# Softmax attention of a streaming encoder: two heads of a pair in one unit of work, instead of one

## What was changed

A unit becomes one block of queries for both heads of a pair: 30 units a layer. Maxima, sums and reciprocals of two heads are two columns of one instruction; for the sample block (v4) the heads lie on partitions 0 to 63 and 64 to 127. `turn` becomes a plain matmul against an identity whose columns are scaled by the reciprocals of the sums (`scaled_id`, made by DVE in `invert`), so `take_out` is gone. `weigh` has the values stationary (64 columns) and the turned probabilities moving (128 columns); its output is feature-major and gathers in banks 4 and 5 for a whole pair, so the PE part of `outputs` is gone. The late mask becomes four more rows of keys and queries (100 instead of 96), loaded by two more DMAs. The sink becomes one more column of the scores. `project` is regrouped in six pieces, R K N E C V: the rotated parts of both heads' queries, keys, the other parts of the queries, the last 64 keys and values, the sum of the rotation (one matmul group for both heads, not one each), values. The head norm moves to u = 15, 16, 18, 19, now in the mla units. `by_itself` stands ahead of every `scores`, `turn` and `weigh`. DVE's loop becomes [`outputs`], [`project`], `bound(u+3)`, `invert(u+2)`, head norm. The output projection takes the tiles in the order 3, 4, 5, 6, 7, 0, 1, 2.

```diff
-UNITS, PAIR_UNITS, PROJECTIONS = 60, 10, 6
-HEAD_HI = 8
-UNIT_Q = (P, P, P, P, SAMPLE)
...
+PAIRS, VARIANTS = 6, 5
+HEAD_NORM, HEAD_HI = (15, 16, 18, 19), 21
+UNITS = PAIRS * VARIANTS
+PIECES = ("R", "K", "N", "E", "C", "V")
...
-    sp.dma_start(kT[0][64:96, PROMPT:PROMPT + PAST], krope_c[L]).then_inc(late_in.sem, 16)
-    sp.dma_start(kT[1][64:96, PROMPT:PROMPT + PAST], krope_c[L]).then_inc(late_in.sem, 16)
+    for a in range(2):
+        sp.dma_start(kT[64:96, a, PROMPT:PROMPT + PAST], krope_c[L]).then_inc(late_in.sem, 16)
+    sp.dma_start(kT[96:100, :, :], late_k_d).then_inc(late_in.sem, 16)
+    sp.dma_start(qT[96:100, :, :], late_q_d).then_inc(late_in.sem, 16)
     sp.dma_start(ukv_w[:, :, :], ukv[L]).then_inc(late_in.sem, 16)
...
 def softmax_exp(L, u):
...
-    act.activation(prob[0:nq, b, 0:nk], src, ACT.Exp, bias=stat[0:nq, b, 1:2],
-                   scale=SWA_SCALE if kind == "swa" else MLA_SCALE,
-                   accum_out=stat[0:nq, b, 2:3]) \
-       .then_inc(exp_done.sem if kind == "swa" else s_free[x % 2].sem, 1)
...
-        hd = pr + 3 * (v // 5)
-        act.activation(stat[0:nq, b, 3:4], par[0:nq, PAR["sink"] + hd:PAR["sink"] + hd + 1],
-                       ACT.Exp, bias=stat[0:nq, b, 1:2]).then_inc(sink_done.sem, 1)
...
+    for a in range(1 if v == 4 else 2):
+        if kind == "swa":
+            ins = act.activation(prob[:, b, a, 0:nk + 1], score[:, b, a, 0:nk + 1], ACT.Exp,
+                                 bias=stat[:, b, 2 + a:3 + a], scale=SWA_SCALE,
+                                 accum_out=stat[:, b, 4 + a:5 + a])
+            if a or v == 4:
+                ins.then_inc(exp_done.sem, 1)
+        elif v < 4:
+            act.activation(prob[:, b, a, 0:nk], s_pair(x)[:, a, 0:nk], ACT.Exp,
+                           bias=stat[:, b, 2 + a:3 + a], scale=MLA_SCALE,
+                           accum_out=stat[:, b, 4 + a:5 + a]).then_inc(s_free[x % 2].sem, 1)
+        else:
+            act.activation(flat[:, 0:nk], s_flat(x)[:, 0:nk], ACT.Exp, bias=stat[:, b, 2:3],
+                           scale=MLA_SCALE, accum_out=stat[:, b, 4:5]).then_inc(s_free[x % 2].sem, 2)
...
 def copy_t(L, u):
...
+    if v == 4:
+        act.activation(probT[0:64, u % 2, 1, 0:P], ps[0:64, 7, 0:P], ACT.Copy)
+        act.activation(probT[:, u % 2, 0, 0:P * (n - 1)], ps[:, 6, 0:P * (n - 1)], ACT.Copy) \
+           .then_inc(probT_ready.sem, 1)
+    else:
+        act.activation(probT[:, u % 2, :, 0:P * n], ps[:, 6:8, 0:P * n], ACT.Copy) \
+           .then_inc(probT_ready.sem, 1)
...
 def head_norm(L, u):
-    part = u / 2
...
-    if part in (0, 1):
-        dve.wait_ge(O_root.sem, O_root.at(L, u // 2 + 1))
-        dve.reciprocal(tmp[:, 2 + u // 2, :], tmp[:, 2 + u // 2, :]).then_inc(O_norm.sem, 1)
-    if part == 2:
+    if u in HEAD_NORM[0:2]:
+        j = HEAD_NORM.index(u)
...
 def bound(L, u):
...
-        dve.scalar_tensor_tensor(score[0:nq, b, 0:nk], dist[0:nq, k0:k0 + nk], -slope / SWA_SCALE,
-                                 src, ALU.mult, ALU.add).then_inc(scored.sem, 1)
-        dve.wait_ge(scored.sem, scored.at(L, u + 1))
-        dve.reduce_max(stat[0:nq, b, 0:1], score[0:nq, b, 0:nk], AX.X) \
-           .then_inc(s_free[x % 2].sem, 1)
-        dve.wait_ge(s_free[x % 2].sem, s_free[x % 2].at(L, x // 2 + 1))
-        dve.tensor_scalar(stat[0:nq, b, 1:2], stat[0:nq, b, 0:1], -SWA_SCALE,
-                          no_sink[0:nq, hd:hd + 1], ALU.mult, ALU.min).then_inc(bound_done.sem, 1)
-        return
...
+        for a in range(2):
...
+                dve.tensor_copy(score[rows, b, 0, nk:nk + 1], sink8[rows, hd:hd + 1])
+            else:
...
+                if a == 0:
+                    dve.tensor_copy(score[:, b, :, nk], sink8[:, pr:6:3])
+            slope = 2.0 ** (-8.0 * (hd + 1) / 6)
+            dve.scalar_tensor_tensor(score[rows, b, at, 0:nk], dist[rows, k0:k0 + nk],
+                                     -slope / SWA_SCALE, s_pair(x)[rows, a, 0:nk],
+                                     ALU.mult, ALU.add).then_inc(s_free[x % 2].sem, 1)
+        slot_wait(dve, L, x)
+        n, src = (1, score[:, b, 0, 0:nk + 1]) if v == 4 else (2, score[:, b, :, 0:nk + 1])
...
+        n, src = 2, s_pair(x)[:, :, 0:nk]
+    dve.reduce_max(stat[:, b, 0:n], src, AX.X).then_inc(scored.sem, 1)
     dve.wait_ge(scored.sem, scored.at(L, u + 1))
-    dve.tensor_scalar(stat[0:nq, b, 1:2], stat[0:nq, b, 0:1], -MLA_SCALE, None,
-                      ALU.mult).then_inc(bound_done.sem, 1)
+    dve.tensor_scalar(stat[:, b, 2:2 + n], stat[:, b, 0:n], -SWA_SCALE if kind == "swa" else -MLA_SCALE,
+                      None, ALU.mult).then_inc(bound_done.sem, 1)
 def invert(L, u):
...
+    dve.reciprocal(stat[:, b, 6:6 + n], stat[:, b, 4:4 + n]).then_inc(recip_done.sem, 1)
     if u >= 2:
-        dve.wait_ge(o_taken.sem, o_taken.at(L, u - 1))
-    if kind == "mla":
...
-    else:
...
-        dve.tensor_tensor(stat[0:nq, b, 3:4], stat[0:nq, b, 2:3], stat[0:nq, b, 3:4],
-                          ALU.add).then_inc(den_done.sem, 1)
-        dve.wait_ge(den_done.sem, den_done.at(L, u + 1))
-        dve.reciprocal(stat[0:nq, b, 4:5], stat[0:nq, b, 3:4]).then_inc(recip_done.sem, 1)
...
-def take_out(L, u):
...
+        dve.wait_ge(turned.sem, turned.at(L, u - 1))
     dve.wait_ge(recip_done.sem, recip_done.at(L, u + 1))
-    dve.tensor_scalar(o_tok[0:nq, (u // PAIR_UNITS) % 2, b, 64 * a:64 * a + 64],
-                      ps[0:nq, 6 + u % 2, 0:64],
-                      stat[0:nq, u % 2, 4:5], None, ALU.mult).then_inc(o_taken.sem, 1)
...
+    dve.tensor_tensor(scaled_id[:, b, 0:n, :], ident[:, :].unsqueeze(1).to_broadcast([P, n, P]),
+                      stat[:, b, 6:6 + n].unsqueeze(2).to_broadcast([P, n, P]), ALU.mult) \
+       .then_inc(id_ready.sem, 1)
+def outputs(L, pair):
+    dve.wait_ge(att_hi.sem, att_hi.at(L, pair + 1))
+    dve.tensor_tensor(hid_lo[:, out_tile(pair), :], out_flat,
+                      hid_hi[:, out_tile(pair), :].bitcast(F32), ALU.subtract).then_inc(att_lo.sem, 1)
 def attention(L):
     bound(L, 0)
...
     invert(L, 0)
+    invert(L, 1)
     bound(L, 2)
     for u in range(UNITS):
-        if u + 1 < UNITS:
-            invert(L, u + 1)
-        if u and u % PAIR_UNITS == 0:
-            outputs(L, u)
+        if u and u % VARIANTS == 0:
+            outputs(L, u // VARIANTS - 1)
         if opens_mla_pair(u + 3):
-            project(L, u + 3)
+            project(L, unit(u + 3)[1])
         if u + 3 < UNITS:
             bound(L, u + 3)
+        if u + 2 < UNITS:
+            invert(L, u + 2)
         head_norm(L, u)
-        take_out(L, u)
-    outputs(L, UNITS)
+    outputs(L, PAIRS - 1)
...
+def project(L, pr):
...
-    rot = x + 1
-    def query(x, a):
...
+    query(X["R", pr], slice(0, P))
+    x = X["K", pr]
     b0 = take_slot(L, x)
     for c in range(2):
         ins = pe.matmul(ps[:, b0 + c, :], wk, ckv[:, 512 * c:512 * c + 512], start=True, stop=True)
     ins.then_inc(s_made[x % 2].sem, 1)
...
+    query(X["N", pr], slice(P, 2 * P))
+    x = X["E", pr]
...
-    query(x + 1, 0)
-    x += 2
+    x = X["C", pr]
+    b0 = take_slot(L, x)
+    for c in range(2):
+        ins = pe.matmul(ps[:, b0 + c, 0:HALF], comb[:, 1, :], tq[:, c * HALF:(c + 1) * HALF],
+                        start=True, stop=True)
+    ins.then_inc(s_made[x % 2].sem, 1)
+    x = X["V", pr]
     b0 = take_slot(L, x)
...
     ins.then_inc(s_made[x % 2].sem, 1)
-    x += 1
-    query(x, 1)
-    for back in (0, 1):
-        pe.wait_ge(s_free[(x - back) % 2].sem, s_free[(x - back) % 2].at(L, (x - back) // 2 + 1))
...
 def scores(L, u):
...
     b0 = take_slot(L, x)
-    if b == 4 and kind == "swa":
...
-    out = ps[:, b0:b0 + 2, :].rearrange("p a n -> p (a n)")
...
-        q, keys = qT[a][rows, t0:t0 + nq], kT[a]
...
-    late_mask = kind == "mla" and b < 4
...
-    if late_mask:
-        ins = pe.matmul(out[:, nk - 64:nk], late[0:1, 0:P], late[0:1, P:P + 64],
-                        start=False, stop=True, skip_group_check=True)
+    by_itself(pe)
+    for a in range(2):
+        if kind == "swa":
+            rows = slice(64 * a, 64 * a + 64)
+            k0 = (0, 0, 128, 256, 512)[v]
+            q, keys = swq[rows, pr, t0:t0 + nq], swk[rows, k0:k0 + nk]
+            to = slice(64 * a, 64 * a + 64) if v == 4 else slice(0, P)
+            ins = pe.matmul(ps[to, b0 + a, 0:nk], q, keys, start=True, stop=True)
+            continue
+        q = qT[0:100, a, t0:t0 + nq]
+        if v < 4:
+            ins = pe.matmul(ps[:, b0 + a, 0:nk], q, kT[0:100, a, 0:nk], start=True, stop=True)
+            continue
+        to = slice(64 * a, 64 * a + 64)
+        pe.matmul(ps[to, b0, 0:512], q, kT[0:100, a, PROMPT:PROMPT + 512], start=True, stop=True)
+        ins = pe.matmul(ps[to, b0 + 1, 0:nk - 512], q, kT[0:100, a, PROMPT + 512:PROMPT + nk],
+                        start=True, stop=True)
     ins.then_inc(s_made[x % 2].sem, 1)
 def turn(L, u):
...
-    exp_wait(pe, L, u)
-    if u >= 2:
```

(37 more changed lines are left out.)

381 lines of the change are left out of this document (176 added, 205 removed).

## The program it belongs to

```python
# A: latent attention, 6 heads, chunk-causal over the whole past (chunk = 64 frames)
s = (q_lat . ckv + q_rope . krope) * 96 ** -0.5
p = softmax(where(chunk_of_key <= chunk_of_query, s, -1e30))
o = (p @ ckv) @ w_uv
# B: window attention, 6 heads on 2 key/value heads, chunks c-2, c-1, c, with a sink
s = (q . k) * 64 ** -0.5 - slope(head) * |distance|          # -1e30 outside the window
m = max(max(s), sink[head])
e = exp(s - m);  p = e / (sum(e) + exp(sink[head] - m));  o = p @ v
```

## Where the time went without the edit

| what | us |
|---|---|
| median of three runs | 2754.89 |
| the three runs | 2752.62, 2754.89, 2775.04 |
| profiled execution, its own time | 2765.83 |
| its span, first to last instruction | 2764.0 |
| mean granted clock of TensorE (1 is 2.4 GHz) | 0.942 |
| PE busy | 2675.2 (97%) |
| PE weight loads busy | 2510.7 (91%) |
| DVE busy | 1299.1 (47%) |
| ACT busy | 799.4 (29%) |
| POOL busy | 264.4 (10%) |

### One profiled run, no edit

One profiled execution on the slowest core, in us unless ns is written; L12 is line 12 of the kernel. 1 busy time (PEld: TensorE's weight loads), 2 busy tenths in 40 slices (PEclk: granted clock), 3 DMA queues, 4 the chain that ended last, 5 costly groups with the idle time before them and its releaser, 6 DMA issues. The chain is left out here.

```text
span 2764.0 us, 49051 instructions
## 1 busy us (share of the span) xinstructions
PE 2675.2 (97%) x19210; PEld 2510.7 (91%) x19210; DVE 1299.1 (47%) x1903; ACT 799.4 (29%) x1257; POOL 264.4 (10%) x155
## 2 busy tenths in 40 slices
PE   5999999998999999999999999999899999999996
PEld 5999999995669999999999999998756799999996
DVE  5434346746434433435653343476453254343356
ACT  3212123424332222223332222242343232122232
POOL 3000004000004000003300000220000040000043
PEclk9999999995879999999999999999758699999998
DMA  3322222110002222222223222221100022222222
GB/s 130 107 84 83 84 79 97 56 61 12 1 1 72 82 84 81 84 79 99 77 77 111 83 84 77 91 89 42 50 1 1 8 77 85 86 81 84 84 92 80
DMA packets 58545, 195.95 MB, mean 71 GB/s; under 512 B 8930, under 2 KB 11235, under 8 KB 58275
## 3 DMA queue, kind: packets, MB, share of 16 engines
q1 hardware_dynamic: 56816, 190.60, 20.8%
q10 hardware_dynamic: 1586, 3.38, 0.4%
HBM read 190.07 MB, written 3.88 MB: 70 GB/s over the span
## 5 line engine op out<-in xcount | busy, mean ns | idle before, releaser
L1290 PE MATMUL ps<-xg_hi,w_hi 128*128 128x288 f32 x3616 | 780.4, 297 | 32.7 <-DVE w_lo L751 28.4
L1290 PE MATMUL ps<-xg_hi,w_lo 128*128 128x288 f32 x3616 | 775.6, 296 | 0.0
L1290 PE MATMUL ps<-xg_lo,w_hi 128*128 128x288 f32 x3616 | 775.4, 296 | 0.0
L1290 PEld LDWEIGHTS ps<-xg_hi,w_hi 128*128 128x128 f32 x3616 | 584.1, 189 | 35.9 <-issue 28.4
L1290 PEld LDWEIGHTS ps<-xg_lo,w_hi 128*128 128x128 f32 x3616 | 584.1, 189 | 0.0
L1290 PEld LDWEIGHTS ps<-xg_hi,w_lo 128*128 128x128 f32 x3616 | 583.9, 189 | 0.0
L751 DVE TENSOR_TENSOR w_lo<-w_raw,w_hi 128x1024 fp32r<-128x1024 f32 x347 | 435.4, 1255 | 240.7 <-ACT w_hi L498 236.3
L498 ACT ACTIVATE w_hi<-w_raw 128x1024 fp32r<-128x1024 f32 x347 | 363.6, 1049 | 430.7 <-PE ps L1290 418.1
L1290 PE MATMUL ps<-hid_hi,w_hi 128*128 128x288 f32 x1664 | 357.9, 297 | 0.0
L1290 PE MATMUL ps<-hid_hi,w_lo 128*128 128x288 f32 x1664 | 357.6, 297 | 0.0
L1290 PE MATMUL ps<-hid_lo,w_hi 128*128 128x288 f32 x1664 | 357.6, 297 | 0.0
(11 more groups left out here) (209 smaller groups left out, 2124.7 us busy)
## 6 DMA issues: line engine op xcount, KB each, us to landing
w_raw<-w_all SPq DMA_DIRECT2D x347, 512.0 KB, 3.4
h<-x_t ACTq DMA_DIRECT2D x1, 2304.0 KB, 9.6
y_t<-y SPq DMA_DIRECT2D x8, 288.0 KB, 2.3
uq_w<-uq SPq DMA_DIRECT2D x2, 768.0 KB, 4.8
...
```

What stands on the lines that cost most here:

```text
L1290: ins = pe.matmul(ps[:, bank(u) + c, 0:HALF], w, m[:, k, c * HALF:(c + 1) * HALF], start=(k == kts[0] and i == 0), stop=(k == kts[-1] and ...
```

## On the chip

New time over old: 0.9671, so faster.

| what | before | after |
|---|---|---|
| median, us | 2755.66 (4 runs) | 2671.26 (4 runs, 2670.47 to 2676.84) |
| ratio, 95% interval | | 0.9671 [0.9627, 0.9714] |
| profiled execution, its span, us | 2765.83, 2764.0 | 2670.47, 2668.1 |
| PE, DVE, ACT busy, us | 2675.2, 1299.1, 799.4 | 2520.3, 1257.1, 775.0 |
| both attention stages, us | 428.1 | 335.9 |

A forecast was written before the change was run, and what follows sets the result against it. PE's stream and clock bound the kernel before, a ring through DVE the new one. Per layer 75.1 + 11.8 + 91.8 = 178.7 us, 357.4 against 428.1; 2765.8 - 70.7 + 14 = 2709 us, range 2678 to 2766.

The forecast's parts named there:

- the ring: Each unit: turn, scores, bound and invert run one behind the other before the next turn, 3.7 us or more.
- The clock in mla: Mla stretches: half as many pairs at 1.2 GHz as before, 1.25 in two layers, adding 14 us.
- The swa part: Up to the first projection: 75.1 us a layer against 79.4, at 1.2 GHz.
- thirteen rings: Swa, following the first turn: two pairs (49.2 us) and v0, v1, v2 of the third (4.8 + 5.6 + 5.0).
- swa units rise: Rival, 8%: swa units also reach 2.4 GHz, 5.6 us less a pair, 29 for two layers: 2680 us.
- The rest of mla: From the first projection's end, two later projections included: 91.8 us a layer at 2.4 GHz.
- the first projections: Each layer's first projection: 11.8 us, of which 1.8 for its start at 1.2 GHz.
- Heads side by side: Swa scores: two heads' matmuls, on different array rows and banks, overlap fully, 1.22 us for both.
- The rival against it: 15%: the two heads don't overlap; 0.9 us more each swa ring, weigh of v3 1 us, 21 us in all: 2730.
- Starts cost more: Rival, 12%: scores and turns each pay 0.25 us for changing over, 30 us in two layers: 2739.
- The head norm out of swa: Swa part: the norm's two reciprocals of 3.74 us, which stopped PE there, have moved out.
- Transposes and the clock: Turns: plain matmuls in place of transposes would hold the clock up where it fell; no size of its own.

The follow-up runs named there:

- e5: Kernel before without its late mask (the 24 small matmuls a layer left out): 2694.2 us (0.9739).
- e6: Changed kernel with the mask's four rows taken out of the big matmuls into small groups of 4 rows, 64 columns behind each: 2711.6 us (0.9799).
- e3: Changed kernel with a semaphore wait holding the second head's matmuls of swa scores and all weigh behind the first's: 2717.8 us (0.9848).
- e9: Like e6 on the changed kernel, but each small group multiplies all 100 rows instead of the mask's 4: 2687.7 us (0.9727).
- e10: Changed kernel with the head norm back in the swa units (u = 0, 1, 3, 4): 2675.1 us (0.969).
- e1: Changed kernel with its turns as transposes against the plain identity, division by the sums left out: 2648.9 us (0.9584).
- e8: Changed kernel with DVE making the scaled identity ahead of the next bound, and turns as transposes against the plain identity: 2596.0 us (0.9384).
- e2: Kernel before with its transposes done as plain f32 matmuls against the plain identity: 2848.4 us (1.0296).
- e7: Changed kernel with weigh turned round as before: turned probabilities stationary, 64 columns of values moving: 2683.8 us (0.9697).

## Review

### Why the prediction was too high, by its own steps

The direction, the ring and most sizes held; the stages took 335.9 us instead of 357.4 + 14 = 371.4. The 35.5 us lie in these terms (14 + 12.9 + 6.0 + 2.6):

- **The clock in mla, 14 us. This step failed.** "Half as many pairs at 1.2 GHz" rested on "PE now waits for DVE in each unit, and such waits stood where the clock fell". The waits came (17 of the first layer's 37 us of waiting for the identity lie in mla) and the clock did not fall. The kernel before already spoke against this reading: the same 0.85 us stood ahead of each of its mla pairs, and behind the first two the clock stayed at 1.00; in the second layer it fell 14 us behind the last such wait, with PE hardly idle for a moment in between:

```profile
719.94 0.49 PE L1558 MATMUL ps<-kT,qT 96*128 96x128 f32 x2 [0.85 <-DVE qT L1086]
...
754.62 0.49 PE L1558 MATMUL ps<-kT,qT 96*128 96x128 f32 x2 [0.85 <-DVE qT L1086]
...
2109.66 0.49 PE L1558 MATMUL ps<-kT,qT 96*128 96x128 f32 x2 [0.85 <-DVE qT L1086]
...
2124.10 1.77 PE L1595 MATMUL ps<-mv,probT 128*128 128x64 f32 x8
```

  The last row is the place of the fall: such a `weigh` took 1.10 us at 2112.69 and takes 1.97 at 1.2 GHz. What let the clock fall was the late mask's groups: e5 takes them alone out of the kernel before and every mla stretch holds 0.95 to 1.00; e6 puts such groups into the changed kernel and it falls from 0.92, 1.00 and 1.00 to 0.74, 0.95 and 0.85. They stood next to the 0.85 us in the earlier trace rows, and the sum priced them at 0.37 us and asked nothing more of them. In the kernel before they cost 24 us of their own and 45 of clock. That the new kernel's clock would rise was foreseen, but without its cause, and so half of it was taken back.
- **The swa part, 12.9 us** (75.1 x 2 against 69.24 + 68.06). About half is a ring that isn't there: thirteen rings were counted from the first turn on, the first at 4.8 us, but DVE makes the identities of units 0 and 1 ahead of `bound(2)`, and the second turn came 634.76 - 633.51 = 1.25 us behind the first, without a wait (1.74 in the second layer). That is 6.6 us. The rest is mostly the clock, forecast at 0.50 and measured at 0.62 and 0.68. A pair took 677.93 - 654.22 = 23.7 us, forecast 24.6: the turn of its v0 takes 0.68 us for two matmuls, as in mla at 1.00 (743.03), the turns of v1 to v3 2.05 for four. The rival "swa units rise" (2680) was true for a part of each pair. `bound` was put at 1.9 and took 1.75.
- **The rest of mla, 6.0 us** (91.8 x 2 against 88.8 x 2), and the first projections, 2.6 (11.8 each, 10.5 measured). That the new mla pair would be slower than the old one at 2.4 GHz was right (e5). A pair and its projection take 773.97 - 743.03 = 30.9 (from one v2's turn to the next), the projection 9.5 of it (758.34 to 767.81), so the pair 21.4, forecast 22.2.
- **Heads side by side**: right, shown by 1.23 us for two and by e3. The rival against it was priced at 21 us and e3 lost 46.6: the price had `weigh` at 1 us only and left out the clock, and e3 adds the waits between the heads, which the rival doesn't have.
- **Starts cost more**: in the turns, no. The Trainium skill ("TensorEngine Tiling (Array Packing)", Tiling Modes) says that a change of mode drains the engine. The 4-row groups agree: 0.26 us more each than 100-row ones of the same columns (e6 and e9, (1.98 - 1.46) / 2). The three modes of a unit are in the measured ring, which came out a little shorter than the forecast without a further price for them.
- **The head norm out of swa**: counted as a stop saved; it was worth about 4 us (e10; 5 in its traced stages).
- **Transposes and the clock**: the Trainium skill ("TensorE: Matmul & The Clock Gate", PE-mode transpose) says that transposes don't count as busy for the clock in the same way, from which the prediction took that plain turns would hold the clock up. All of e1 and the swa part of e8 agree (swa 0.56 against 0.62, and 0.63 against 0.77); the mla part of e8 shows no difference, and the first mla stretch of e2 the opposite sign (0.63 against 0.95).

What stays open: why the swa part shows 0.62 and 0.68 after and 0.50 before. It rises there around the change of pairs (1.00 from 673.91 to 677.93 us, in which PE has a matmul in flight for 2.04 of 4.02 us) and falls back in the longer units (0.50 from 658.10 to 669.12). Overlap (e3: 0.52, 0.65), the form of `weigh` (e7: 0.55, 0.57) and of the turn (e1: 0.56) each take some of it away; but the same swa code showed 0.57 and 0.62 in e9 and 0.68 and 0.67 in e6, so differences of 0.1 in one trace settle little. How the short groups act on the clock was not seen either, only that they do.
